# Token statistics of an encoder block by ScalarE from token-major copies, in place of squares on GpSimd and sums on VectorE

## The chip, the cores and the metric

One Trainium2 chip, one program on all 8 cores, no communication between them. The metric is the device time in microseconds (us) of the slowest core. Engines are TensorE (PE in the rows, PEld is its weight load), VectorE (DVE), ScalarE (ACT), GpSimd (POOL) and SyncE (SP), which here only issues DMAs.

## The reference, cut to what matters

```python
def _rmsnorm(x, w):
    y = x * lax.rsqrt(jnp.mean(x * x, axis=-1, keepdims=True) + RMS_EPS)
    return y * w
...
u = _rmsnorm(h, attn_norm_w)                  # h = x: 1024 tokens x 1024
proj = einsum('bsd,de->bse', u, w_in)         # split into qa ka va hq hff hfb hi hg
y_na = neighbourhood attention of qa, ka, va  # 8 heads, window 8 x 16 on a 16 x 64 grid
y_hg = bidirectional gated linear recurrence  # 4 heads, gates from hff, hfb
h = h + einsum('bse,ed->bsd', concat(y_na, y_hg), w_out)
u = _rmsnorm(h, mlp_norm_w)
h = h + einsum('bsf,fd->bsd', square(relu(einsum(u, w_up))), w_down)
```

All is float32. The change is about `mean(x * x)` of the first norm alone: one number for each token.

## The kernel before

Each core owns 128 tokens, and computes for them everything. For the recurrence it also needs keys, gates and values of the other 896 tokens, and for the attention keys and values of a window of 576 tokens. So it loads x feature-major (features on partitions) in three sets: its own 128 tokens, the 896 others in groups of 512, 256 and 128, and, later, the window in two halves of 288. The norm's weights are put on x when it is split into a high and a low part (`tokens_hi` L658 on ScalarE, `tokens_lo` L933 on VectorE); the factor 1/rms of a token is put on the results of the products, either along the free dimension from a tile that has it on every partition (`rs_oth`, `rs_own`, `rs_win`) or as a column with one token a partition (`rs_col`).

A product is three matmuls: high times high, high times low, low times high (`product`, L1223 to L1225 in the rows). Weights come as 56 panels of 1 MB. ScalarE makes the high half of each (`panel_hi` L650), and VectorE or GpSimd the low half (`split_lo` L531, L534 in the rows). Panel 0 is wM 0, 1 is wM 1, 2 is w2 0, 3 is hv 0, 4 is w2 1, 5 is w1 0, 9 is wm 1, 13 is hq 1, 14 is hg 0, 16 is hg 1. GpSimd splits panels 3, 6, 8, 16 and later ones, VectorE the others named here.

TensorE works through a list of 92 units (L68): g4 0, g4 1, oM 0, g4 2, g4 3, oM 1, g2 0, hv 0, tM 0, g2 1, tM 1, hv 1, g1 0, hv 2, g1 1, t1 0, hv 3, t1 1, om 0, hv 4, om 1, tm 0, hv 5, hv 6, tm 1, hv 7, then q 0, q 1, tq 0, hq 0, tq 1, hq 1, thq 0, hg 0, thq 1, k 0, k 1 and so on through attention, the output projection and the MLP. g4 are gate projections of the 512 group, g2 and g1 those of the smaller groups, oM and om those of the own tokens, hv values. Every engine has a loop over the same list and does its part of each unit in that order: no engine can take a later unit's work first. On ScalarE the part of g4 and g2 is `gate` (L697, three activations, after VectorE's `gate_input` L953), that of oM, om and g1 is `own_gate` (L726), and panels are split ahead of chosen units: panel 4 before oM 0, panel 5 before g2 0.

The statistics: GpSimd squares half of the pieces of the 512 group, ScalarE the other half (L664), VectorE adds them up (`sum_squares` L947). GpSimd squares and adds the other groups and the window (`square_tokens` L608), in the window with one large square of ScalarE (L858). TensorE's `statistics(j)` (L1230) multiplies the sums, with features still on the partitions, by a matrix of 1/1024: this gives the mean on every partition, and by a second set of small matmuls the columns. ScalarE's `roots(j)` (L672) takes logarithm and exponential of both. j is 0 behind g4 2, 1 behind oM 1, 2 behind hg 0 (L1525). TensorE's statistics wait for `x_sum_pool` and `x_sum_dve`, and for the roots of the set before.

SP issues the loads in one order (L560 to L570): the pieces of panel 0 and the 512 group in turn, own tokens, panel 1, constants, the 256 group, panel 2, the 128 group, panel 3, masks, then panels 4 and up, each behind a wait until its buffer is free. The window's loads stand behind hv 7.

Of the kernel before, what the change touches and what calls it, by code (L numbers as in the profile page):

```python
# [21 lines left out]
ALU = mybir.AluOpType  # L22
ACT = mybir.ActivationFunctionType
# [3 lines left out]
P = 128  # L27
# [119 lines left out]
SQUARED_BY_EACH = KT // 2  # L147
# [69 lines left out]
SQUARES_BEFORE = next(n for n in LO_BY_POOL if n >= BASE_HI and LAST_UNIT[BEFORE_IN_HI[n]] >= UNIT[("hv", 7)])  # L217
# [3 lines left out]
def hybrid_block(nc, panels, x_own, x_oth, x_win, x_tok, consts, lev_masks, na_mask, na_bias, out):  # L221
    ctx = ExitStack()
    with ctx:
# [283 lines left out]
        def x_sum_place(b):  # L507
            kind, t0, n, _ = X_BLOCKS[b]
            return {"g": rs_oth, "o": rs_own, "w": rs_win}[kind][:, t0:t0 + n]

        STATS = (
            ((1, 1), ((rs_oth[:, 0:512], bank[6], 0),),
             [(t, rs_oth[:, P * t:P * t + P]) for t in range(4)] + [(7, rs_own[:, :])]),
            ((3, 1), ((rs_oth[:, 512:768], bank[6], 0),), [(t, rs_oth[:, P * t:P * t + P]) for t in range(4, 7)]),
            ((5, 1), ((rs_win[:, 0:KHALF], bank[6], 0), (rs_win[:, KHALF:KEYS], bank[7], 0)),
             [(8 + t, rs_win[:, a:a + n]) for t, (a, n) in enumerate(KEY_TILES)]),
        )
        COL0 = 320  # L520
        ALL_ROWS, LAST_KEYS = slice(0, P), slice(0, KEY_TILES[4][1])
        COL_TILES = (((ALL_ROWS, 0, 4), (ALL_ROWS, 7, 8)), ((ALL_ROWS, 4, 7),), ((ALL_ROWS, 8, 12), (LAST_KEYS, 12, 13)))
# [21 lines left out]
        def _(sp):  # L544
# [19 lines left out]
            sp.dma_start(cst[:, 0:C_NW], consts[:, 0:C_NW]).then_inc(const_load, 16)  # L564
            load_x(B_2)
            load_panel(2)
            load_x(B_1)
            load_panel(3)
            sp.dma_start(lev_mask[:, :, :].rearrange("p n i -> p (n i)").bitcast(I32), lev_masks).then_inc(mask_load, 16)
            sp.dma_start(key_mask[:, :].bitcast(I32), na_mask).then_inc(mask_load, 16)  # L570
            for n in range(4, len(PANELS)):
                if n == WINDOW_BEFORE:

                    sp.wait_ge(proj_done, UNIT[("hv", 7)] + 1)
                    load_x(B_WIN)
                    load_x(B_WIN + 1)
# [15 lines left out]
        def _(pool):  # L592
            own = [0]

            def step(ins):
                ins.then_inc(pool_own, 1)
                own[0] += 1
                pool.wait_ge(pool_own, own[0])

            def square_major(b):  # L600

                pool.wait_ge(x_load[b], 16)
                for j, k in enumerate(range(*X_BLOCKS[b][3])):
                    if k % 2:
                        raw = x_part(b, 0)[:, j, :]
                        pool.tensor_tensor(sq_major[:, k, :], raw, raw, ALU.mult).then_inc(x_sq_pool, 1)

            def square_tokens(b):  # L608

                n = X_BLOCKS[b][2]  # L610
                sq = sq_win[:, b - B_WIN, :, :] if b >= B_WIN else sq_rest[:, :, 0:n]
                if b >= B_WIN:
                    pool.wait_ge(*freed(UNIT[("g2", 1)]))
                if b > B_WIN:
                    pool.wait_ge(x_sq_act, SQUARED_BY_EACH + 1)
# [12 lines left out]
            for b in range(FIRST_PIECES):
                square_major(b)
# [1028 lines left out]
```

## Time and profile before

| | |
|---|---|
| median of 3 runs | 415.64 us (415.43 to 415.83) |
| span of the profiled execution, slowest core (core 0) | 413.9 us |
| spans of the 8 cores | 408.3 to 413.9 us |
| TensorE matmul busy | 355.0 us (86%) |
| VectorE busy | 290.8 us (70%) |
| ScalarE busy | 228.6 us (55%) |
| GpSimd busy | 172.3 us (42%) |
| read from HBM | 68.64 MB |

The profiled execution has no time of its own beside its span, first to last instruction of a core; the medians of runs contain what lies around the span too. Busy time counts an instruction from its start to its end, also while it is blocked by another engine. In the rows, the times of a timeline are the start from the span's start and the duration, in us; in brackets stands the idle time of the engine just before it, and what ended it.

### The profile page before, as it was taken

What the parts mean: (1) busy time and instruction counts of PE and PEld (TensorE: products, weight loads), DVE (VectorE), ACT (ScalarE), POOL (GpSimd) and SP (SyncE); (2) the same over time, 40 slices, a digit from 0 to 9 for tenths busy, and PEclk for the clock granted to TensorE, in tenths of its full rate; (3) what the DMA queues carried; (4) which work ended last, traced back from release to release, by engine and by line L of the source; (5) the groups of instructions that cost most, each with busy time, mean ns of one, the idle gap of its engine ahead of it and who ended that gap; (6) DMA issues with size and microseconds to landing.
All of it is one profiled execution on the core that took longest, in us unless ns stands there. A gap on an engine that the chain in (4) does not pass through costs nothing.

```text
span 413.9 us, 6083 instructions; the slowest of 8 cores (408.3 to 413.9 us)
## 1 busy us (share of the span) xinstructions
PE 355.0 (86%) x2420; PEld 326.7 (79%) x2420; DVE 290.8 (70%) x306; ACT 228.6 (55%) x356; POOL 172.3 (42%) x56
## 2 busy tenths in 40 slices
PE   4879949989999975799689899999897499599996
PEld 1657849989999965688589799999896399489984
DVE  1689996925970239979997738121769959968993
ACT  2668239299774378624525345343696357457730
POOL 0369910043100098508500300014939579946840
PEclk9599969999999996969899999998999699979999
DMA  6996022222620596502203228019999989949301
GB/s 110 317 292 241 13 91 101 103 101 103 204 101 2 131 321 241 205 0 103 101 2 119 70 67 272 4 57 292 325 338 328 384 269 312 345 177 290 139 0 51
DMA packets 16380, 69.55 MB, mean 168 GB/s; under 512 B 1504, under 2 KB 6368, under 8 KB 9312
## 3 DMA queue, kind: packets, MB, share of 16 engines
q1 hardware_dynamic: 15344, 67.37, 49.0%
q10 hardware_dynamic: 1008, 1.80, 1.7%
q8 instruction: 19, 0.31, 0.3%
q14 instruction: 9, 0.07, 0.1%
HBM read 68.64 MB, written 0.52 MB: 167 GB/s over the span
## 4 chain that ended last, share of the span: by engine, by line
PE 26%; DVE 22%; ACT 3%; issue 2%; DVEq 0%; ACTq 0%
DVE w_lo L534 8%; DVE a_tok L1192 7%; PE bank L1223 6%; PE bank L1225 6%; PE bank L1224 6%; PE bank L1465 3%; ACT w_hi L656 2%; PE wide L1440 1%; DVE far_keys L1028 1%; PE bank L1456 1%; DVE k_both L1201 1%; DVE kT L1063 1%; DVE aT L1105 1%; PE wide L1484 1%; DVE queries L1031 1%
## 5 line engine op out<-in xcount | busy, mean ns | idle before, releaser
L534 POOL TENSOR_TENSOR w_lo<-w_raw,w_hi 128x2048 fp32r<-128x2048 f32 x24 | 125.5, 5237 | 168.5 <-ACT w_hi L656 168.4
L534 DVE TENSOR_TENSOR w_lo<-w_raw,w_hi 128x2048 fp32r<-128x2048 f32 x31 | 92.6, 2992 | 29.4 <-ACT w_hi L656 29.4
L656 ACT ACTIVATE w_hi<-w_raw 128x2048 fp32r<-128x2048 f32 x55 | 103.4, 1912 | 4.3 <-DMA w_raw<-panels 2.5
L1192 DVE TENSOR_TENSOR a_tok<-a_tok 128x256 f32<-128x256 f32 x16 | 35.4, 2214 | 11.7 <-ACT a_tok L897 11.6
L1223 PE MATMUL bank<-w_hi,xg_hi 128*128 128x256 f32 x128 | 36.7, 287 | 2.4 <-DVE w_lo L534 2.4
L1223 PE MATMUL bank<-w_hi,xo_hi 128*128 128x256 f32 x96 | 28.7, 298 | 10.2 <-DVE w_lo L534 7.9
L1223 PE MATMUL bank<-w_hi,uT 128*128 128x256 f32 x128 | 36.3, 283 | 0.5 <-DVE uT L1100 0.5
L1224 PE MATMUL bank<-w_lo,xg_hi 128*128 128x256 f32 x128 | 36.2, 283 | 0.0
L1225 PE MATMUL bank<-w_hi,xg_lo 128*128 128x256 f32 x128 | 36.2, 283 | 0.0
L1225 PE MATMUL bank<-w_hi,uT 128*128 128x256 f32 x128 | 35.9, 281 | 0.0
L1224 PE MATMUL bank<-w_lo,uT 128*128 128x256 f32 x128 | 35.9, 280 | 0.0
L1223 PE MATMUL bank<-xg_hi,w_hi 128*128 128x512 f32 (+1 forms) x64 | 24.2, 378 | 12.5 <-DVE xg_lo L944 6.3
L1223 PE MATMUL bank<-w_hi,aT 128*128 128x512 f32 x64 | 28.1, 439 | 0.0
L1223 PEld LDWEIGHTS bank<-w_hi,xo_hi 128*128 128x128 f32 x96 | 19.0, 198 | 11.1 <-ACT own_tok L733 6.4
L1225 PE MATMUL bank<-w_hi,xo_lo 128*128 128x256 f32 x96 | 27.7, 288 | 0.0
L1224 PE MATMUL bank<-w_lo,xo_hi 128*128 128x256 f32 x96 | 27.7, 288 | 0.0
L1223 PEld LDWEIGHTS bank<-w_hi,xg_hi 128*128 128x128 f32 x128 | 24.5, 192 | 2.6 <-issue 2.6
L1224 PE MATMUL bank<-w_lo,aT 128*128 128x512 f32 x64 | 26.4, 412 | 0.0
L1225 PE MATMUL bank<-w_hi,aT 128*128 128x512 f32 x64 | 26.4, 412 | 0.0
L1223 PEld LDWEIGHTS bank<-xg_hi,w_hi 128*128 128x128 f32 x64 | 13.6, 212 | 16.0 <-issue 6.7
L1223 PEld LDWEIGHTS bank<-w_hi,uT 128*128 128x128 f32 x128 | 24.1, 188 | 1.2 <-DVE uT L1100 0.7
L1223 PE MATMUL bank<-xw_hi,w_hi 128*128 128x288 f32 x64 | 21.7, 338 | 3.5 <-DVE xw_lo L944 3.5
(208 smaller groups left out, 989.3 us busy)
## 6 DMA issues: line engine op xcount, KB each, us to landing
w_raw<-panels SPq DMA_DIRECT2D x55, 1024.0 KB, 8.4
xw_raw<-x_win SPq DMA_DIRECT2D x2, 1152.0 KB, 11.0
xg_raw<-x_oth SPq DMA_DIRECT2D x4, 512.0 KB, 11.7
bias<-na_bias ACTq DMA_DIRECT2D x6, 288.0 KB, 3.1
xg_raw<-x_oth SPq DMA_DIRECT2D x1, 1024.0 KB, 18.2
w_raw<-panels SPq DMA_DIRECT2D x3, 256.0 KB, 11.5
bias<-na_bias SPq DMA_DIRECT2D x2, 288.0 KB, 10.0
xg_raw<-x_oth SPq DMA_DIRECT2D x2, 256.0 KB, 8.9
```

Of the source, the lines that this page charges most:

```text
L534: eng.tensor_tensor(w_lo[SLOT[n]][:, :], w_raw[SLOT[n]][:, :], w_hi[HI_SLOT[n]][:, :].bitcast(F32), ALU.subtract).then_inc(done, 1)
L656: act.activation(w_hi[HI_SLOT[n]][:, :], w_raw[SLOT[n]][:, :], ACT.Copy).then_inc(w_hi_done, 1)
L1028: step(dve.tensor_tensor(changing(far_keys[:, :], n), changing(near(n), n), changing_factor(n), ALU.mult))
L1031: dve.tensor_tensor(q, q, query_factor(n), ALU.mult).then_inc(lev_moved, 1)
L1063: ins = dve.scalar_tensor_tensor(kT[:, p, KHALF * half:KHALF * half + KHALF], qk_raw[:, j % 2, :], cst[:, C_QK + 1:C_QK + 2], qk_sq[:, j % ...
L1105: dve.tensor_tensor(aT[:, j % 2, 1, :], bank[6 + j % 2][:, 0:256], aT[:, j % 2, 0, :].bitcast(F32), ALU.subtract).then_inc(aT_lo, 1)
L1192: dve.tensor_tensor(a, a, a, ALU.mult).then_inc(a_sq_done, 1)
L1201: dve.tensor_scalar(g_sig_in[:, :], g_out[:, :], GATE_MIN, None, ALU.max).then_inc(g_clamped, 1)
L1223: pe.matmul(dst, a[0], b[0], start=first, stop=False)
L1224: pe.matmul(dst, a[0], b[1], start=False, stop=False)
L1225: return pe.matmul(dst, a[1], b[0], start=False, stop=last)
L1465: ins = pe.matmul(bank[3][:, 64 * h:64 * h + 64], pT[0:n, h, t, :], v_win[0:n, t, 64 * h:64 * h + 64], start=t == 0, stop=t == 4)
```

## The change

The host also gives x token-major, 13 tiles of 128 tokens x 1024 features: tiles 0 to 6 are the other tokens, 7 the own tokens, 8 to 12 the window (the last one 64 tokens). SP loads tiles 0 to 3 and 7 behind the constants, 4 to 6 behind panel 3, and one of 8 to 12 ahead of each of panels 5 to 9; tile 8 waits until tiles 4 to 6 are squared. ScalarE squares a tile with the sum along the free dimension in one instruction, straight into its column of `rs_col`, and takes the roots of the columns alone. TensorE then spreads columns over rows: the column, broadcast as the one operand, times the identity. ScalarE copies the result from PSUM into the row tiles. GpSimd's squares and sums, VectorE's sums and ScalarE's squares of the pieces are gone.

```diff
+        ROWS_OF = ((0, 1, 2, 3, 7), (4, 5, 6), (8, 9, 10, 11, 12))
+        COL_RANGES = (((0, 4), (7, 8)), ((4, 7),), ((8, 12), (12, 13)))
+        BROADCAST = ((0, 1, 2, 3), (4, 5), (8, 9, 10, 11, 12))
+ROWS_BEFORE = {5 + i: 8 + i for i in range(5)}
+SQUARES_IN = {("hv", 1): (8, 9), ("om", 0): (10,), ("hv", 5): (11,), ("hv", 6): (12,)}
...
+            def load_rows(t):
+                j = next(j for j in range(3) if t in ROWS_OF[j])
+                if t == ROWS_OF[2][0]:
+                    sp.wait_ge(rows_squared, rows_count(ROWS_OF[1][-1]))
+                n = rows_valid(t)
+                sp.dma_start(rows_in(t)[0:n, :], x_rows[t, 0:n, :]).then_inc(rows_load[j], 16)
...
             load_panel(1)
             sp.dma_start(cst[:, 0:C_NW], consts[:, 0:C_NW]).then_inc(const_load, 16)
+            for t in ROWS_OF[0]:
+                load_rows(t)
             load_x(B_2)
             load_panel(2)
             load_x(B_1)
             load_panel(3)
+            for t in ROWS_OF[1]:
+                load_rows(t)
...
             for n in range(4, len(PANELS)):
+                if n in ROWS_BEFORE:
+                    load_rows(ROWS_BEFORE[n])
...
-            for b in range(FIRST_PIECES):
-                square_major(b)
-            square_tokens(B_OWN)
-            square_tokens(B_2)
-            square_tokens(B_1)
             for n in LO_BY_POOL:
-                if n == SQUARES_BEFORE:
-                    square_tokens(B_WIN)
-                    square_tokens(B_WIN + 1)
+                if n == ZERO_BEFORE:
                     pool.wait_ge(part_done, 3)
                     pool.memset(qz[:, :, :], 0.0).then_inc(qz_zero, 1)
                 split_lo(pool, n, w_lo_pool)
...
-                    if b < B_OWN and (k0 + k) % 2 == 0:
-                        act.activation(sq_major[:, k0 + k, :], x_part(b, 0)[:, k, :], ACT.Square).then_inc(x_sq_act, 1)
...
+            def square_rows(t):
+                j = next(j for j in range(3) if t in ROWS_OF[j])
+                act.wait_ge(rows_load[j], 16 * (len(ROWS_OF[j]) if j < 2 else t - 7))
+                n = rows_valid(t)
+                act.activation(rows_in(t)[0:n, :], rows_in(t)[0:n, :], ACT.Square,
+                               accum_out=rs_col[0:n, t:t + 1]).then_inc(rows_squared, 1)
+
+            def column_roots(j):
+                act.wait_ge(rows_squared, rows_count(ROWS_OF[j][-1]))
+                for a, e in COL_RANGES[j]:
+                    n = rows_valid(a)
+                    cols = rs_col[0:n, a:e]
+                    step(act.activation(cols, cols, ACT.Ln, scale=1.0 / D, bias=eps_col[0:n, 0:1]))
+                    act.activation(cols, cols, ACT.Exp, scale=-0.5).then_inc(rs_cols, 1)
+
+            def take_rows(j):
+                act.wait_ge(stat_done, j + 1)
...
+                    n = P * len(BROADCAST[j])
+                    act.activation(rs_oth[:, 512 * j:512 * j + n], wide[:, 0, 0:n], ACT.Copy).then_inc(rs_done, 1)
...
             panel_hi(1)
+            for t in ROWS_OF[0]:
+                square_rows(t)
+            column_roots(0)
             tokens_hi(B_2)
             panel_hi(2)
+            take_rows(0)
             tokens_hi(B_1)
             panel_hi(3)
-            roots(0)
...
                 elif kind in ("oM", "om", "g1"):
+                    if (kind, i) == ("oM", 1):
+                        for t in ROWS_OF[1]:
+                            square_rows(t)
+                        column_roots(1)
                     own_gate(u)
                     if (kind, i) == ("oM", 1):
-                        roots(1)
+                        take_rows(1)
...
-                        act.activation(sq_win[:, 1, :, :], x_part(B_WIN + 1, 0), ACT.Square).then_inc(x_sq_act, 1)
...
+                for t in SQUARES_IN.get((kind, i), ()):
+                    square_rows(t)
+                if (kind, i) == ("hv", 7):
+                    column_roots(2)
                 if STATISTICS_AFTER.get((kind, i)) == 2:
-                    roots(2)
+                    take_rows(2)
...
-            sum_squares(sq_major, rs_oth[:, 0:512])
...
             def statistics(j):
 
-                pe.wait_ge(x_sum_pool, STATS[j][0][0])
-                pe.wait_ge(x_sum_dve, STATS[j][0][1])
+                pe.wait_ge(rs_cols, sum(len(r) for r in COL_RANGES[:j + 1]))
...
-                for src, b, c in STATS[j][1]:
-                    pe.matmul(b[:, c:c + src.shape[1]], d_mean, src, start=True, stop=True)
-                for t, src in STATS[j][2]:
-                    ins = pe.matmul(bank[7][0:src.shape[1], COL0 + 2 * t:COL0 + 2 * t + 2], src, d_mean[:, 0:2], start=True, stop=True)
+                for i, t in enumerate(BROADCAST[j]):
+                    n = rows_valid(t)
+                    dst = wide[:, i // 4, P * (i % 4):P * (i % 4) + n]
+                    ins = pe.matmul(dst, rs_col[0:n, t:t + 1].to_broadcast([n, P]), ident[0:n, 0:n], start=True, stop=True)
                 ins.then_inc(stat_done, 1)
```

## Rows read from the trace of the kernel before

**Rows 1.** Timeline of TensorE: the matmuls that ended its waits behind 50 us
```profile
57.16 0.58 PE L1223 MATMUL bank<-xg_hi,w_hi 128*128 128x256 f32 x1 [6.23 <-DVE keys L969]
...
84.53 0.36 PE L1223 MATMUL bank<-w_hi,xg_hi 128*128 128x256 f32 x1 [2.42 <-DVE w_lo L534]
...
114.72 0.35 PE L1223 MATMUL bank<-w_hi,xo_hi 128*128 128x256 f32 x1 [1.70 <-DVE w_lo L534]
...
159.59 0.55 PE L1223 MATMUL bank<-w_hi,xo_hi 128*128 128x256 f32 x1 [6.22 <-DVE w_lo L534]
...
176.89 0.58 PE L1223 MATMUL bank<-xw_hi,w_hi 128*128 128x288 f32 x1 [3.46 <-DVE xw_lo L944]
```

**Rows 2.** Timeline of VectorE and GpSimd, 43 to 58 us
```profile
43.02 11.29 DVE L944 SCALAR_TENSOR_TENSOR xg_lo<-xg_raw,cst,xg_hi 128x256 fp32r<-128x256 f32 x8
...
49.05 4.58 POOL L534 TENSOR_TENSOR w_lo<-w_raw,w_hi 128x2048 fp32r<-128x2048 f32 x1
...
54.23 2.28 DVE L534 TENSOR_TENSOR w_lo<-w_raw,w_hi 128x2048 fp32r<-128x2048 f32 x1
...
56.43 0.68 DVE L969 TENSOR_TENSOR keys<-bank,rs_oth 128x512 f32<-128x512 f32 x1
...
57.49 2.18 DVE L944 SCALAR_TENSOR_TENSOR xg_lo<-xg_raw,cst,xg_hi 128x128 fp32r<-128x128 f32 x8
```

**Rows 3.** DMA issues, us to landing; then windows: ..., granted clock, DMA share, GB/s
```profile
cst<-consts SPq DMA_DIRECT2D x1, 260.0 KB, 14.9
...
27.50:30.00 2.50, 0.25 (x2) 0.20 (x2) 2.50 (x8) 0.02 (x1) 0.70 (x2) 1.00 0.92 280
...
35.00:37.50 2.50, 2.50 (x13) 2.07 (x12) 2.46 (x2) 2.50 (x6) 2.50 (x2) 1.00 0.97 382
```

**Rows 4.** Timeline of ScalarE, 30 to 44 us
```profile
30.54 3.31 ACT L665 ACTIVATE xg_hi<-xg_raw,cst 128x256 fp32r<-128x256 f32 x8 [3.02 <-DMA xg_raw<-x_oth]
...
36.22 2.43 ACT L665 ACTIVATE xg_hi<-xg_raw,cst 128x128 fp32r<-128x128 f32 x8
...
42.91 0.26 ACT L679 ACTIVATE rs_col<-wide,eps_col 128x4 f32<-128x4 f32 x1
...
43.74 0.20 ACT L680 ACTIVATE rs_col<-rs_col 128x1 f32<-128x1 f32 x1
```

**Rows 5.** Timeline of ScalarE at the first score exponential
```profile
218.56 0.78 ACT L791 ACTIVATE probs<-probs,s_min 128x576 f32<-128x576 f32 x1 [3.00 <-DVE s_min L1076]
...
219.34 0.43 ACT L780 ACTIVATE qk_sq<-qk_raw 128x288 f32<-128x288 f32 x1
```

**Rows 6.** Timeline of ScalarE through the gates, 60 to 70 us
```profile
60.77 0.63 ACT L687 ACTIVATE keys<-keys 128x512 f32<-128x512 f32 x1 [1.06 <-DVE keys L971]
...
62.73 1.90 ACT L656 ACTIVATE w_hi<-w_raw 128x2048 fp32r<-128x2048 f32 x1
...
64.53 0.40 ACT L687 ACTIVATE own_tok<-own_tok 128x256 f32<-128x256 f32 x1
...
69.71 0.40 ACT L687 ACTIVATE own_tok<-own_tok 128x256 f32<-128x256 f32 x1
```

**Rows 7.** Timeline of GpSimd and VectorE, 188 to 194 us
```profile
188.17 4.60 POOL L534 TENSOR_TENSOR w_lo<-w_raw,w_hi 128x2048 fp32r<-128x2048 f32 x1 [14.75 <-ACT w_hi L656]
...
188.30 4.79 DVE L1063 SCALAR_TENSOR_TENSOR kT<-qk_raw,cst,qk_sq 128x288 f32<-128x288 f32 x1
...
193.18 0.46 DVE L1045 TENSOR_TENSOR qk_raw<-bank,rs_win 128x288 f32<-128x288 f32 x1
```

**Rows 8.** Timeline of VectorE, ScalarE and GpSimd in the window stage
```profile
155.11 7.65 DVE L534 TENSOR_TENSOR w_lo<-w_raw,w_hi 128x2048 fp32r<-128x2048 f32 x2 [5.27 <-ACT w_hi L656]
...
156.33 1.91 ACT L656 ACTIVATE w_hi<-w_raw 128x2048 fp32r<-128x2048 f32 x1 [1.25 <-DMA w_raw<-panels]
...
167.67 5.75 POOL L534 TENSOR_TENSOR w_lo<-w_raw,w_hi 128x2048 fp32r<-128x2048 f32 x1 [3.22 <-ACT w_hi L656]
...
168.89 7.86 DVE L944 SCALAR_TENSOR_TENSOR xw_lo<-xw_raw,cst,xw_hi 128x288 fp32r<-128x288 f32 x8
```

More of the change, by code:

```diff
@@ L214, in first_after, with hybrid_block @@
     return next(n for n in range(BASE_SLOTS, len(PANELS)) if BEFORE_IN_SLOT[n] is not None and LAST_UNIT[BEFORE_IN_SLOT[n]] >= UNIT[unit])
-SQUARES_BEFORE = next(n for n in LO_BY_POOL if n >= BASE_HI and LAST_UNIT[BEFORE_IN_HI[n]] >= UNIT[("hv", 7)])
+ZERO_BEFORE = next(n for n in LO_BY_POOL if n >= BASE_HI and LAST_UNIT[BEFORE_IN_HI[n]] >= UNIT[("hv", 7)])
+ROWS_BEFORE = {5 + i: 8 + i for i in range(5)}
+SQUARES_IN = {("hv", 1): (8, 9), ("om", 0): (10,), ("hv", 5): (11,), ("hv", 6): (12,)}
 WINDOW_BEFORE, BIAS_BEFORE = first_after(("hv", 7)), first_after(("hq", 1))
-def hybrid_block(nc, panels, x_own, x_oth, x_win, x_tok, consts, lev_masks, na_mask, na_bias, out):
+def hybrid_block(nc, panels, x_own, x_oth, x_win, x_rows, x_tok, consts, lev_masks, na_mask, na_bias, out):
     ctx = ExitStack()
@@ L505, in x_part, with rows_in, rows_valid, rows_count @@
             return t[:, k0:k1, t0:t0 + n]
[L507 to L522, printed above, removed]
+        ROWS_OF = ((0, 1, 2, 3, 7), (4, 5, 6), (8, 9, 10, 11, 12))
+        COL_RANGES = (((0, 4), (7, 8)), ((4, 7),), ((8, 12), (12, 13)))
+        BROADCAST = ((0, 1, 2, 3), (4, 5), (8, 9, 10, 11, 12))
+        def rows_in(t):
+            if t < 4:
+                return rows_major[:, t, :]
+            return rows_near[:, t - 4, :] if t < 8 else rows_win[:, t - 8, :]
+        def rows_valid(t):
+            return KEY_TILES[4][1] if t == 12 else P
+        def rows_count(t):
+            order = [m for tiles in ROWS_OF for m in tiles]
+            return order.index(t) + 1
         def wait_panel(eng, n):
@@ L670, in inverse_root @@
                 act.activation(dst, dst, ACT.Exp, scale=-0.5).then_inc(done, 1)
-            def roots(j):
-                act.wait_ge(stat_done, j + 1)
-                jobs = [(dst, b[:, c:c + dst.shape[1]], eps_col[:, 0:1]) for dst, b, c in STATS[j][1]]
-                for rows, a, e in COL_TILES[j]:
-                    jobs.append((rs_col[rows, a:e], bank[7][rows, COL0 + 2 * a:COL0 + 2 * e:2], eps_col[rows, 0:1]))
-                for dst, src, eps in jobs:
-                    step(act.activation(dst, src, ACT.Ln, bias=eps))
-                    ins = act.activation(dst, dst, ACT.Exp, scale=-0.5)
-                    if dst is jobs[-1][0]:
-                        ins.then_inc(rs_done, 1)
-                    else:
-                        step(ins)
+            def square_rows(t):
[12 more added lines that the diff above has]
+            def take_rows(j):
+                act.wait_ge(stat_done, j + 1)
+                if j == 2:
+                    act.wait_ge(*freed(UNIT[("g2", 1)]))
+                    act.activation(rs_win[:, 0:512], wide[:, 0, :], ACT.Copy).then_inc(act_own, 1)
+                    own[0] += 1
+                    act.activation(rs_win[:, 512:KEYS], wide[:, 1, 0:KEYS - 512], ACT.Copy).then_inc(rs_done, 1)
+                else:
+                    n = P * len(BROADCAST[j])
+                    act.activation(rs_oth[:, 512 * j:512 * j + n], wide[:, 0, 0:n], ACT.Copy).then_inc(rs_done, 1)
             def logistic(t):
@@ L856, in _ @@
                         tokens_hi(B_WIN)
-                        act.wait_ge(x_load[B_WIN + 1], 16)
-                        act.activation(sq_win[:, 1, :, :], x_part(B_WIN + 1, 0), ACT.Square).then_inc(x_sq_act, 1)
                 elif kind == "tq":
@@ L945, in tokens_lo @@
                                              x_part(b, 1)[:, j, :].bitcast(F32), ALU.mult, ALU.subtract).then_inc(x_lo_done, 1)
-            def sum_squares(sq, dst):
-                for m in (4, 2):
-                    step(dve.tensor_tensor(sq[:, 0:m, :], sq[:, 0:m, :], sq[:, m:2 * m, :], ALU.add))
-                dve.tensor_tensor(dst, sq[:, 0, :], sq[:, 1, :], ALU.add).then_inc(x_sum_dve, 1)
             def gate_input(u):
@@ L1647 @@
             "panels": _np.stack(stack), "x_own": turned(own), "x_oth": turned(others), "x_win": turned(window),
+            "x_rows": _np.concatenate([x[others], x[own], x[window], _np.zeros((13 * P - S - KEYS, D), _np.float32)]).reshape(13, P, D),
             "x_tok": _np.ascontiguousarray(x[own]), "consts": _np.ascontiguousarray(_np.concatenate(consts, axis=1)),
```

51 lines of the change are left out of this document (7 added, 44 removed).

## The prediction

> **What bounds the kernel now.** I read the table of cores first: core 0 is the slowest, and all times here are from its span of 413.9 us. The page then shows TensorE busy for 86% of the span, so what a change is worth is what it does to TensorE's few idle stretches. I went to TensorE's timeline and kept each matmul that had to wait [rows 1]. There are five behind the first 50 us: 6.23 us ahead of the unit g2 0 (start 57.16), 2.42 us ahead of g1 0, 1.70 us ahead of om 1, 6.22 us ahead of hq 1 and 3.46 us ahead of k 1. Each ends on VectorE. The reader is to see that between those places TensorE runs without a gap: a delay put in ahead of g2 0 is only won back where one of these waits stands. Then I read ScalarE and VectorE over the first 70 us. GpSimd's squares and VectorE's sums hold up VectorE there: eight splits of the second token block take 11.29 us [rows 2], though eight of half the size take 2.18 us when GpSimd rests. That is the cost which the change takes away. But after the change ScalarE, not VectorE, has to deliver, so I follow ScalarE.
>
> **The first rows on DMA.** Five tiles of 512 KB (2.62 MB) are put on SP's queue behind the constants and ahead of the second token block, panel 2, the third block and panel 3. The constants land 14.9 us after their issue at 11.58, at 26.5 [rows 3]. The queue moves 280 GB/s in one stretch and 382 GB/s in another [rows 3]; 2.62 MB cost 9.4 or 6.9 us. I take 7.9, between them, since pieces of 4 KB lie between the small pieces of the first stretch and the panels of the second. The tiles are in at 34.4, and all that stands behind them is 7.9 us later: the second block, used at 30.54 when it came [rows 4], at 38.4, panel 3 by about 46.5.
>
> **ScalarE's chain.** It is an in-order engine and had waited for the second block anyway. A square with its sum is not in the trace. The nearest row is the score exponential with an accumulator: 576 elements, from 218.56 to the next instruction at 219.34, 0.78 us [rows 5]. The 2048-element copy takes 1.90 and the 512-element exponential 0.63 us [rows 6], 0.83 ns an element; 448 elements more make 1.15 us a tile. Bounds: 0.95 (half the 2048 copy, no accumulator) to 1.25. Now in order: five squares 5.75 us, to 40.2. The roots of the columns are today's four small instructions, 42.91 to 43.94 [rows 4], 1.0 us: 41.2. The second block's eight copies take 3.3: 44.5. Panel 2's copy takes 1.8 (62.73 to 64.53 [rows 6]): 46.3. The 512-column copy from PSUM, in place of two root instructions over 512 columns, 0.6: 46.9. Third block 2.4 [rows 4]: 49.2. Panel 3, 1.8: 51.0. The squares removed from the first pieces (four of 0.63 us) give nothing back: ScalarE waited for DMA after them. The gates of g4 0 then start at 51.0, where they start at 57.66 today.
>
> **GpSimd against VectorE.** GpSimd loses all its squares, and its first work is now the low half of panel 3, right behind ScalarE's copy: 51.0, for 4.58 us [rows 2]. VectorE begins on panel 2 at 46.3: 2.2 us, then the g4 0 input 1.06 us, to 49.6, then eight splits of the third block (2.1 us) [rows 2]. Five are done at 51.0. What happens then is in [rows 7]: GpSimd starts at 188.17, a VectorE operation with two tiles of SBUF starts at 188.30 and takes 4.79 us where it has 0.50 to do, while the one that reads PSUM passes in 0.46 us. So three splits stand until 55.6; g4 1's input is complete at 57.4 instead of 52.8. The Trainium skill, SBUF — State Buffer, section "SBUF: two separate sides", has this as an exclusive lock held for the whole instruction, by which whichever starts first makes the other block fully. By that rule this step costs what the row says; if the two engines shared the port instead, half of the 4.4 us would go and the sum below would be 2 us smaller. The rule speaks against the change at this place, and the trace agrees (4.79 us).
>
> **The new wait.** TensorE's statistics(1) today asks only for sums that GpSimd has made by then; the roots come later. After the change it waits for the third count of the column roots, and ScalarE issues those in its unit oM 1, behind the gates g4 0 to g4 3, panel 4 and the own gate of oM 0. From the start of g4 1's gate to that point is 60.77 to 69.71, 8.94 us [rows 6]: 57.4 becomes 66.3. Three squares 3.45, roots 0.5, two broadcasts on TensorE 0.3 (cheaper than what they replace): g2 0 starts at 70.6. Today 57.16. **First term: +13.4 us.** Behind statistics(1) on TensorE stands everything: g2 0, hv 0, tM 0, g2 1. ScalarE and VectorE have caught up by then, so the two waits behind it vanish. g1 0 waits today for a low half that VectorE makes after its scan; the scan now starts at about 66.3 where it started at 69.87, while TensorE comes 13 us later: −2.42. om 1 likewise: −1.70. Panel 5's load is moved behind ScalarE's squares of tiles 4 to 6 (69.8) and one tile; it lands near 76, while ScalarE may only copy it when g2 0 ends, near 78: no cost. If that slack went, each us of it would be a us at g1 0, 18 us later. Tiles 9 to 12 each put 1.4 us ahead of a panel that ScalarE copies 5 us or more after its place comes free: nothing. Squares of tiles 8 to 12 and the last column roots, 6.8 us, fall where ScalarE, busy for 55% of the span, waits for TensorE's units: nothing. At statistics(0) TensorE stands from about 35.5 to 41.3; g4 3 and oM 1 still end by 52, before 70. The first matmul behind the 6.23 us wait takes 0.58 us, the one behind 2.42 us takes 0.36 [rows 1]: the slower pace after a long wait is paid today already, no new term.
>
> **The window stage.** It starts from hv 7 as before, bound by its loads. Two panel splits of VectorE take 7.65 us from 155.11 [rows 8], with GpSimd adding squares beside them; alone they are 2 x 2.28 us, but panel 14 is only there at 158.2 (156.33 plus 1.91 [rows 8]), so VectorE is through at 160.4 instead of 162.7: −2.3. GpSimd's panel 16 at 167.67 still blocks the second half's splits (7.86 us [rows 8]), so the 2.3 is kept, not enlarged; bounds 0 and 3.5 (the whole wait before k 1). ScalarE's one big square (2.1 us) and TensorE's longer statistics(2) go too, both beside waits. From k 1 on VectorE's order is unchanged: no term.
>
> **Sum.** +13.4 − 2.42 − 1.70 − 2.3 = +7.0 on 413.9, 420.9 us. Around the span lie 415.64 − 413.9 = 1.7 us, the median against this profile: **422.6 us**. With the low ends (6.9 us for the rows, 0.95 a tile, 3.5 won in the window) it is 418.8; with the high ends (9.4, 1.25, 0) about 427.
>
> **The rivals.**
> **The block misses.** If GpSimd starts panel 3 only when g4 1's input is through, or g4 1's pieces slip past it, 4.4 us of the first term go: 418.2. For it: VectorE needs to be only 1.8 us earlier or ScalarE's copy of panel 3 that much later (a late panel 3). Against: ScalarE has 4.75 us between panel 2 and panel 3, VectorE 6.5 us, whatever the DMA does. Chance 0.15.
> **Faster.** The three blocks on VectorE's chain behind k 1 (12.4 us; the first is [rows 7], decided by 0.13 us) fall apart when VectorE comes 2.3 us earlier against GpSimd: if the operation with 0.5 us to do is first, GpSimd waits instead. It decides when two of them, 8.6 us, go: 422.6 − 8.6 = 414.0. Against: two panels stand back to back on GpSimd there, so the next operation is caught instead. Chance 0.09, with one block and a low first term making no difference, 0.06 (about 415.6).
> **More than I count.** The load of panel 5, bound to ScalarE's squares, becomes the wait before g1 0, or new blocks appear where the engines now run in step: one block, 4.4 us, on top: 427. For it: the release is now later than today by 20 us. Against: the slack above. Chance 0.14.
> That the change does not do what it says I leave out: the sums and squares are gone from the code.
>
> **How the numbers follow.** Chances: my forecast 0.56, block misses 0.15, more 0.14, no difference 0.06, faster 0.09. A measurement of this kernel tells about 0.2% (0.8 us) from no change. Slower by more takes the forecast, the missed block and the larger case: 0.85. The likeliest case alone spans 419 to 426. The range for 8 in 10 takes in the missed block with its low ends and part of the larger case: 416.5 to 427.
>
> **What would show it.** Right: TensorE's wait ahead of statistics(1) or g2 0 grows to 15 us and more, released by ScalarE's column roots; g2 0 starts near 70; ScalarE's five squares start near 34 and take near 1.15 us each; one split of the third block takes over 4 us beside GpSimd's panel 3; no wait before g1 0 and om 1; hv 7 about 9 us later than today. Wrong: g2 0 before 62, or a wait before g1 0 on DMA, or a shift at hv 7 that is gone by k 1. If g2 0 starts before 57, the whole argument on ScalarE's order is wrong.

## The result, and the profile after

The changed kernel takes 421.91 us (median of 4 runs, 421.79 to 427.88) beside 415.74 us for the kernel before on the same chip: 1.0152 times as long, 95% interval 1.0133 to 1.0171, or 6.2 us more. A second measurement on another chip gave 1.0217 (1.0154 to 1.0281). In some runs of several kernels here a pair of cores or a die was granted a lower TensorE clock, and ratios leave out most runs that this lengthened while medians of single kernels do not, so where the two differ I go by the ratio.

The table of cores, of the profile after:

```profile
core 0: 412.0 us, clock 0.942
core 1: 418.5 us, clock 0.927
core 2: 412.2 us, clock 0.937
core 3: 418.2 us, clock 0.931
core 4: 420.0 us, clock 0.923
```

The slowest core is now core 4 (before 412.7 us), no longer core 0. All rows below are of core 4 where nothing else is said. The page's first part:

```profile
PE 355.7 (85%) x2408; PEld 328.2 (78%) x2408; DVE 268.7 (64%) x303; ACT 235.3 (56%) x373; POOL 128.5 (31%) x29
...
HBM read 75.19 MB, written 0.52 MB: 180 GB/s over the span
```

VectorE has 22 us less to do and GpSimd 44 us less, ScalarE 7 us more, TensorE the same. 6.55 MB more are read. By busy time alone the change looks like a success. The cost is in the table of TensorE's waits (engine and line; what it waited for: us in total, times, longest):

```profile
PE wide L1223 <- ACT rs_col L657: 21.5, 2, 16.2
PE wide L1464 <- DVE a_tok L1173: 14.3, 5, 7.5
PE bank L1204 <- DVE w_lo L535: 6.9, 3, 5.3
...
PE bank L1399 <- DVE k_both L993: 0.7, 1, 0.7
```

The first row is new: both statistics wait for ScalarE's column roots. The row of a_tok, which belongs to the second half, is as before (14.4 us there). TensorE's timeline behind 39 us has these waits up to hq 1, and beside them one of 0.22 us behind om 1; the rows without brackets mark the start of g2 0 and the first matmul behind hv 7:

```profile
39.55 2.08 PE L1223 MATMUL wide<-cst,rs_col 128*128 128x128 f32 x8 [5.29 <-ACT rs_col L657]
...
68.14 1.22 PE L1223 MATMUL wide<-cst,rs_col 128*128 128x128 f32 x4 [16.22 <-ACT rs_col L657]
69.01 0.56 PE L1204 MATMUL bank<-xg_hi,w_hi 128*128 128x256 f32 x1
...
123.28 0.36 PE L1204 MATMUL bank<-w_hi,xo_hi 128*128 128x256 f32 x1 [0.78 <-DVE w_lo L535]
...
148.59 0.61 PE L1376 MATMUL wide<-h_v,keys 128*128 128x128 f32 x4
...
166.48 0.55 PE L1204 MATMUL bank<-w_hi,xo_hi 128*128 128x256 f32 x1 [5.29 <-DVE w_lo L535]
```

The 6.23 us ahead of g2 0 [rows 1] have become 16.22 us ahead of statistics(1), and g2 0 starts at 69.01. The wait before g1 0 is gone. The one before om 1 is not: 0.78 us stand there at 123.28, and 0.78 to 0.81 on each of the eight cores. The one before hq 1 is there (5.29), and of the one before k 1 (3.46 [rows 1]) the 0.7 us for `k_both` are left. ScalarE's timeline tells how the 68.14 comes about:

```profile
33.21 1.06 ACT L647 ACTIVATE rows_major<-rows_major 128x1024 f32<-128x1024 f32 x1 [7.12 <-DMA rows_near<-x_rows]
34.18 0.18 ACT L647 ACTIVATION_READ_ACCUMULATOR rows_major<-rows_major 128x1 f32 x1
34.27 1.04 ACT L647 ACTIVATE rows_major<-rows_major 128x1024 f32<-128x1024 f32 x1
...
39.41 3.29 ACT L635 ACTIVATE xg_hi<-xg_raw,cst 128x256 fp32r<-128x256 f32 x8
...
49.03 0.61 ACT L672 ACTIVATE keys<-keys 128x512 f32<-128x512 f32 x1
...
55.39 0.63 ACT L672 ACTIVATE keys<-keys 128x512 f32<-128x512 f32 x1 [4.33 <-DVE keys L953]
...
64.31 1.04 ACT L647 ACTIVATE rows_near<-rows_near 128x1024 f32<-128x1024 f32 x1
...
67.88 0.20 ACT L657 ACTIVATE rs_col<-rs_col 128x3 f32<-128x3 f32 x1
...
76.82 1.92 ACT L628 ACTIVATE w_hi<-w_raw 128x2048 fp32r<-128x2048 f32 x1 [7.04 <-PE bank L1206]
```

The rows are in at 33.21 and the gates start at 49.03; g4 1's gate waits 4.33 us for VectorE. From there ScalarE has no gap up to the roots at 67.88: the three squares of the second set stand behind the gates of g4 0 to g4 3, panel 4 and the own gate of oM 0. Their data were not what they waited for: the third experiment below squares the same tiles at 50.68 without a wait for a DMA. Panel 5 (76.82) waited for TensorE, not for its load. What held VectorE is in its timeline and GpSimd's:

```profile
44.53 2.29 DVE L535 TENSOR_TENSOR w_lo<-w_raw,w_hi 128x2048 fp32r<-128x2048 f32 x1 [1.32 <-ACT w_hi L628]
...
47.80 6.50 DVE L932 SCALAR_TENSOR_TENSOR xg_lo<-xg_raw,cst,xg_hi 128x128 fp32r<-128x128 f32 x8
54.22 0.68 DVE L951 TENSOR_TENSOR keys<-bank,rs_oth 128x512 f32<-128x512 f32 x1
54.93 0.43 DVE L953 TENSOR_SCALAR keys<-keys 128x512 f32<-128x512 f32 x1
...
49.20 4.68 POOL L535 TENSOR_TENSOR w_lo<-w_raw,w_hi 128x2048 fp32r<-128x2048 f32 x1 [48.76 <-ACT w_hi L628]
```

Eight splits that take 2.18 us alone [rows 2] take 6.50 beside GpSimd's panel 3 (6.46 to 6.50 on the eight cores): 4.3 us of block. The Trainium skill, SBUF — State Buffer, section "SBUF: two separate sides", calls the pair of ports that these two engines share an exclusive lock for a whole instruction; by that rule a block ends when GpSimd's instruction does, and the trace agrees: GpSimd's instruction ends at 49.20 + 4.68 = 53.88, the blocked splits right behind it at 54.30.

In the window stage VectorE's timeline no longer has a split beside a squaring GpSimd:

```profile
163.93 2.29 DVE L535 TENSOR_TENSOR w_lo<-w_raw,w_hi 128x2048 fp32r<-128x2048 f32 x1 [5.04 <-ACT w_hi L628]
167.43 2.29 DVE L535 TENSOR_TENSOR w_lo<-w_raw,w_hi 128x2048 fp32r<-128x2048 f32 x1 [1.21 <-ACT w_hi L628]
169.64 3.52 DVE L932 SCALAR_TENSOR_TENSOR xw_lo<-xw_raw,cst,xw_hi 128x288 fp32r<-128x288 f32 x8
...
178.71 5.21 DVE L1039 SCALAR_TENSOR_TENSOR qz<-qk_raw,cst,qk_sq 64x256 f32<-64x256 f32 x2
```

Against 7.65 us for the two panels [rows 8]. GpSimd's panel 16 still blocks VectorE once, but now at the two `qz` operations (5.21 us), where it was at the splits (7.86 [rows 8]).

Since cores differ, I took the start of three instructions on every core, before and after, and their means over the 8 cores. "State parts" is TensorE's first matmul behind q 0, right after hv 7 (148.59 above); "queries" is VectorE's operation that opens the stage behind k 1.

| mean over the cores, us | g2 0 | state parts | queries |
|---|---|---|---|
| before | 55.23 | 137.82 | 175.45 |
| after | 68.58 | 147.99 | 181.88 |
| shift | +13.35 | +10.16 | +6.43 |

So: 13.35 us are lost ahead of g2 0, 3.2 won back between g2 0 and hv 7, and 3.7 won in the window stage.

### The profile page after: what moved, and what is told of

Read it like the earlier page. It is cut to its first block, busy times and chain, and to the rows that moved or that the text cites. A ratio compares the mean times of both kernels' runs of the same rounds, so it can differ in the third digit from the quotient of the medians.

```text
span 420.0 us, 6004 instructions; the slowest of 8 cores (412.0 to 420.0 us)
## 1 busy us (share of the span) xinstructions
PE 355.7 (85%) x2408; PEld 328.2 (78%) x2408; DVE 268.7 (64%) x303; ACT 235.3 (56%) x373; POOL 128.5 (31%) x29
## 4 chain that ended last, share of the span: by engine, by line
PE 28%; DVE 19%; ACT 3%; issue 2%; DVEq 0%; ACTq 0%
DVE w_lo L535 8%; PE bank L1204 7%; PE bank L1206 7%; PE bank L1205 7%; DVE a_tok L1173 6%; PE bank L1445 3%; ACT w_hi L628 2%; PE wide L1420 2%; DVE far_keys L1010 1%; PE bank L1436 1%; DVE k_both L1182 1%; PE bank L1399 1%; DVE kT L1045 1%; PE wide L1464 1%; PE bank L1411 1%
## 5 line engine op out<-in xcount | busy, mean ns | idle before, releaser
L535 POOL TENSOR_TENSOR w_lo<-w_raw,w_hi 128x2048 fp32r<-128x2048 f32 x24 | 127.4, 5316 | 238.3 <-ACT w_hi L628 238.3
L535 DVE TENSOR_TENSOR w_lo<-w_raw,w_hi 128x2048 fp32r<-128x2048 f32 x31 | 89.6, 2892 | 34.5 <-ACT w_hi L628 34.5
L932 DVE SCALAR_TENSOR_TENSOR xg_lo<-xg_raw,cst,xg_hi 128x512 fp32r<-128x512 f32 (+2 forms) x24 | 15.5, 705 | 16.2 <-ACT xg_hi L635 16.2
L1205 PEld LDWEIGHTS bank<-w_lo,uT 128*128 128x128 f32 x128 | 24.2, 189 | 0.6
```

The lines of the kernel that those rows point to most:

```text
L535: eng.tensor_tensor(w_lo[SLOT[n]][:, :], w_raw[SLOT[n]][:, :], w_hi[HI_SLOT[n]][:, :].bitcast(F32), ALU.subtract).then_inc(done, 1)
L932: dve.scalar_tensor_tensor(x_part(b, 2)[:, j, :], x_part(b, 0)[:, j, :], norm_w(k), x_part(b, 1)[:, j, :].bitcast(F32), ALU.mult, ALU.subt ...
L1205: pe.matmul(dst, a[0], b[1], start=False, stop=False)
```

## The experiments

Each is compared with the kernel before on the same chip (415.92 us in the first four, 415.97 us in the last three), and its edit is made on the changed kernel where nothing else is said. To compare with the change as well, a ratio stands beside its 1.0152, and the mean start of statistics(1) over the 8 cores beside its 67.7 us.

**Statistics(1) behind g2 1.** If TensorE's order alone made the cost, asking for the roots later should give it all back.

```diff
-STATISTICS_AFTER = {("g4", 2): 0, ("oM", 1): 1, ("hg", 0): 2}
+STATISTICS_AFTER = {("g4", 2): 0, ("g2", 1): 1, ("hg", 0): 2}
...
                 if kind in ("g4", "g2"):
+                    if (kind, i) == ("g2", 0):
+                        take_rows(1)
                     gate(u)
...
-                    if (kind, i) == ("oM", 1):
-                        take_rows(1)
```

> TensorE's statistics(1) is moved from behind oM 1 to behind g2 1, and ScalarE takes its result ahead of the gate of g2 0; nothing else. Theory A (the order on ScalarE: TensorE stands ahead of g2 0 only because the roots of tiles 4 to 6 come behind four gates): the 16 us wait behind oM 1 is gone, g2 0 starts at 52 to 53 and not at 68, and a wait of 1 to 4 us comes up ahead of g1 0, because panel 5's load still hangs on the squares of tiles 4 to 6; median 409 to 413 us, below the kernel before. Theory B (traffic: 6.8 MB more of loads and 14 us more of ScalarE's work are what costs): g2 0 starts earlier but the time is lost again in the next 50 us; 418 to 422 us.

Measured: 0.9877 (0.9815 to 0.9938), which is 410.8 us; the median of all five runs is 418.8. g2 0 starts at 50.5 in the mean (52 to 53 expected), and state parts at 138.0, 10 us earlier than in the change. Of the 16 us wait 0.30 is left on the slowest core, but a new one of 8.37 us stands ahead of g1 0. TensorE's and ScalarE's timelines:

```profile
68.17 0.71 PE L1223 MATMUL wide<-cst,rs_col 128*128 128x128 f32 x4 [0.30 <-ACT rs_col L657]
...
84.08 0.55 PE L1204 MATMUL bank<-w_hi,xg_hi 128*128 128x256 f32 x1 [8.37 <-DVE w_lo L535]
```
```profile
67.91 0.21 ACT L657 ACTIVATE rs_col<-rs_col 128x3 f32<-128x3 f32 x1
...
78.18 1.91 ACT L628 ACTIVATE w_hi<-w_raw 128x2048 fp32r<-128x2048 f32 x1 [8.78 <-DMA w_raw<-panels]
```

The wait that the prediction held for hidden, panel 5's load bound to ScalarE's squares, is real: once TensorE no longer stands at statistics(1), the load is what it waits for. I had expected 1 to 4 us there. Over the cores the wait ahead of g1 0 is 3.6 to 3.9 us on cores 0, 3, 4 and 6 and 7.5 to 8.4 on cores 1, 2, 5 and 7, so one core of each pair (0 and 1, 2 and 3 and so on) gets panel 5 some 4 us later than the other; the section on the hardware has more of this.

**GpSimd's panel 3 behind the gates.** The block by itself.

```diff
                     pool.memset(qz[:, :, :], 0.0).then_inc(qz_zero, 1)
+                if n == 3:
+                    pool.wait_ge(*freed(UNIT[("g4", 3)]))
                 split_lo(pool, n, w_lo_pool)
```

> GpSimd waits with the low half of panel 3 until VectorE has taken g4 3. Theory A with the block: the third block's eight splits on VectorE take 2.2 us instead of 6.5, g4 1's gate starts at about 51 instead of 55.4, g2 0 about 4.3 us earlier; hv 0 may wait a little for panel 3; median 417 to 419 us. If the block is paid anywhere else instead, or the two engines share the port: 421 to 423 us.

Measured: 1.0018 (0.9990 to 1.0045), median 417.86. VectorE and GpSimd on its slowest core:

```profile
47.83 2.19 DVE L934 SCALAR_TENSOR_TENSOR xg_lo<-xg_raw,cst,xg_hi 128x128 fp32r<-128x128 f32 x8
...
54.99 5.29 DVE L535 TENSOR_TENSOR w_lo<-w_raw,w_hi 128x2048 fp32r<-128x2048 f32 x1 [1.24 <-ACT w_hi L630]
...
53.37 4.76 POOL L535 TENSOR_TENSOR w_lo<-w_raw,w_hi 128x2048 fp32r<-128x2048 f32 x1 [52.93 <-DVE keys L953]
```

The splits take 2.19 us, and the block has moved to panel 4's split (5.29 instead of 2.29), which ScalarE's chain does not wait for. Statistics(1) start at 63.1, 4.6 us earlier; state parts 4.5 us earlier. So the block is worth 4.6 us here (4.4 in the prediction), since it lies on ScalarE's chain.

**The second set's squares ahead of the gates.**

```diff
             panel_hi(3)
+            for t in ROWS_OF[1]:
+                square_rows(t)
+            column_roots(1)
...
-                    if (kind, i) == ("oM", 1):
-                        for t in ROWS_OF[1]:
-                            square_rows(t)
-                        column_roots(1)
                     own_gate(u)
```

> ScalarE squares tiles 4 to 6 and takes their roots right behind the copy of panel 3, ahead of all gates; nothing else. Theory A: TensorE stands behind oM 1 for 2 to 4 us instead of 16, g2 0 at 54 to 56; the gates start 3.5 to 4.5 us later but VectorE has by then passed GpSimd's panel 3, so they run without a gap; no wait ahead of g1 0; median 407 to 412 us, below the kernel before by 4 us or more. Theory B: 418 us and more, since loads and work are all still there.

Measured: 0.9853 (0.9802 to 0.9904), median 410.79: 6 us faster than the kernel before by the ratio, 5 by the medians. TensorE on the slowest core:

```profile
54.54 0.71 PE L1222 MATMUL wide<-cst,rs_col 128*128 128x128 f32 x4 [1.48 <-ACT rs_col L657]
...
80.74 0.35 PE L1203 MATMUL bank<-w_hi,xg_hi 128*128 128x256 f32 x1 [2.04 <-DVE w_lo L535]
```

Statistics(1) start at 53.1 in the mean, 14.6 us earlier than in the change, and wait 1.5 to 3.0 us over the cores (2 to 4 expected). g2 0 starts at 53.6. VectorE's splits are still blocked here (6.51 us beside GpSimd), and it costs nearly nothing: the next gate waits 0.52 us, because ScalarE has the squares to do meanwhile. A wait of 2.04 us is back ahead of g1 0, where I expected none: the kernel before has one there too (2.42 [rows 1]). Ahead of om 1 all eight cores wait 2.2 us (the kernel before 0.8 to 1.8).

**Squares of 128 features instead of 1024.** The squares' duration apart from their place. The sums leave out seven eighths of the features, so every token's factor is another than the reference's.

```diff
-                act.activation(rows_in(t)[0:n, :], rows_in(t)[0:n, :], ACT.Square,
+                act.activation(rows_in(t)[0:n, 0:128], rows_in(t)[0:n, 0:128], ACT.Square,
```

> Each square with its sum goes over 128 of the 1024 features only (the sums leave out seven eighths, so every norm factor is wrong); the loads stay whole. Each of the 13 squares is 0.7 to 0.75 us shorter, eight of them on the chain to g2 0. Theory A: g2 0 is 5 to 6 us earlier, less 0 to 1 where the copies of the second block or of panel 2 now wait for their load; median 416 to 418 us. If the loads alone set the chain: 2 us or less, 420 us.

Measured: 1.0045 (0.9996 to 1.0093), which is 417.8 us; the median of all ten runs is 420.3. Statistics(1) start at 61.7, 6.0 us earlier; a square takes 0.29 us instead of 1.04, and eight times 0.75 is that 6.0. Fifteen us of TensorE's wait stay on the slowest core (15.50): it is the place in ScalarE's order that costs, more than the squares. VectorE's and GpSimd's rows on core 0:

```profile
45.88 2.19 DVE L932 SCALAR_TENSOR_TENSOR xg_lo<-xg_raw,cst,xg_hi 128x128 fp32r<-128x128 f32 x8
47.98 0.68 DVE L951 TENSOR_TENSOR keys<-bank,rs_oth 128x512 f32<-128x512 f32 x1
48.70 4.01 DVE L953 TENSOR_SCALAR keys<-keys 128x512 f32<-128x512 f32 x1
...
47.57 4.85 POOL L535 TENSOR_TENSOR w_lo<-w_raw,w_hi 128x2048 fp32r<-128x2048 f32 x1 [47.12 <-ACT w_hi L628]
```

Here the splits are through 0.5 us after GpSimd starts, and the block catches g4 1's own input two instructions later: 4.01 us where it takes 0.43. That is so on five cores (4.01 to 4.08); on the other three the splits themselves are caught, at 6.43. So it isn't enough for VectorE to be a little earlier.

**The change once more**, to see how far chips differ.

> The changed kernel as it is, beside the kernel before on the chip that runs the others of this group. A repeat of the result: 421 to 423 us, ratio 1.013 to 1.017. It is the yardstick for the runs on a chip of their own; a ratio below 1.01 would mean that the differences between the experiments and the changed kernel have to be read from these ratios alone.

Measured: 1.0217 (1.0154 to 1.0281), above the 1.013 to 1.017 expected. Of the four runs the lowest, 421.6 us, is the first result again; it is 1.0135 of 415.97. The other three (425.6 to 429.0) have cores with a granted clock of 0.869 to 0.883, and one of them is in the ratio. In the profile of the lowest, core 0 is the slowest (419.8 us), with statistics(1) waiting 17.24 us.

**The window's squares cut, in the kernel before.** The one gain by itself. GpSimd squares two of eight pieces of the first half, ScalarE one of the second, and GpSimd adds once for each half; so the factors of the window's tokens are not the reference's.

```diff
+                elif b == B_WIN:
...
+                    for half in range(2):
+                        raw = x_part(b, 0)[:, KT // 2 * half, :]
+                        pool.tensor_tensor(sq[:, half, :], raw, raw, ALU.mult).then_inc(x_sq_pool, 1)
...
-                        act.activation(sq_win[:, 1, :, :], x_part(B_WIN + 1, 0), ACT.Square).then_inc(x_sq_act, 1)
+                        act.activation(sq_win[:, 1, 0:1, :], x_part(B_WIN + 1, 0)[:, 0:1, :], ACT.Square).then_inc(x_sq_act, 1)
```

> The kernel before, with the window's squares cut down: GpSimd squares two of the eight feature pieces of the first half, ScalarE one of the second half, and GpSimd adds once for each (the window's norm factors leave out the other features and are wrong). This is the change's window part alone, with its loads and squares at no cost. By the third term of the sum: hq 1 starts 2.2 us earlier after hv 7, VectorE is through with its two panels in 2 x 2.3 us instead of 7.65, k 1 is 2 to 3.5 us earlier, and that stays to the end: 412.5 to 414 us. By the rival (the window stage is bound by its loads, and what VectorE wins it waits for): k 1 less than 1 us earlier, 415 to 416 us.

Measured: 0.9910 (0.9874 to 0.9946), median 412.69: 3.7 us faster by the ratio, 3.3 by the medians. State parts start where they did (137.9 in the mean, 137.8 in the kernel before), queries are 3.5 us earlier, and the cores end 5.0 us earlier in the mean. VectorE's rows on the slowest core look like those of the change, from 154.75 on:

```profile
154.75 2.29 DVE L534 TENSOR_TENSOR w_lo<-w_raw,w_hi 128x2048 fp32r<-128x2048 f32 x1 [5.65 <-ACT w_hi L668]
157.63 2.29 DVE L534 TENSOR_TENSOR w_lo<-w_raw,w_hi 128x2048 fp32r<-128x2048 f32 x1 [0.59 <-ACT w_hi L668]
159.84 3.52 DVE L956 SCALAR_TENSOR_TENSOR xw_lo<-xw_raw,cst,xw_hi 128x288 fp32r<-128x288 f32 x8
...
169.02 5.25 DVE L1069 SCALAR_TENSOR_TENSOR qz<-qk_raw,cst,qk_sq 64x256 f32<-64x256 f32 x2
```

**A load semaphore for each tile**, on top of the third experiment: ScalarE squares a tile when it is there, and not when five are.

```diff
-        rows_load, rows_squared, rs_cols = [sem(f"rows_load{j}") for j in range(3)], sem("rows_squared"), sem("rs_cols")
+        rows_load, rows_squared, rs_cols = [sem(f"rows_load{j}") for j in range(13)], sem("rows_squared"), sem("rs_cols")
...
-                sp.dma_start(rows_in(t)[0:n, :], x_rows[t, 0:n, :]).then_inc(rows_load[j], 16)
+                sp.dma_start(rows_in(t)[0:n, :], x_rows[t, 0:n, :]).then_inc(rows_load[t], 16)
...
-                act.wait_ge(rows_load[j], 16 * (len(ROWS_OF[j]) if j < 2 else t - 7))
+                act.wait_ge(rows_load[t], 16)
```

> The version with the roots of tiles 4 to 6 ahead of the gates, and now ScalarE waits for each tile's own load instead of for all five: the squares run while the other tiles land. By theory A ScalarE's chain is the bound up to g2 0: four squares of 1.04 us leave it, statistics(0) runs at 36 to 37 instead of 41, g2 0 at 50 to 52 instead of 55; median 405 to 408 us. By theory B (the loads are the bound) the second block's copy then waits for its load, and the time is that of the version before, 410 to 411 us.

Measured: 0.9890 (0.9863 to 0.9918), median 410.52, not to be told from the third experiment and slower than the 405 to 408 expected. The edit does what it should: squares run from 24.87 on, g2 0 starts at 50.9 in the mean as expected, statistics(1) at 50.1 instead of 53.1, state parts at 134.7 instead of 137.1, queries at 168.4 instead of 171.0. The wait of theory B is there too, but small: the second block's copy waits 0.8 to 1.7 us for its load over the cores. The slowest core of the profile is one with a lower clock:

```profile
core 1: 402.9 us, clock 0.949
core 2: 404.2 us, clock 0.892
core 3: 408.2 us, clock 0.878
...
core 5: 403.2 us, clock 0.953
```

All six runs had a lowest clock of 0.875 to 0.886; the third experiment had that in one of four. Among the cores with a clock above 0.92, the last one ended at 403.2 to 407.2 us over the six runs, and at 407.2 to 409.9 over the four of the third experiment, 2.7 us later in the mean. So this version gains 2 to 3 us over the third in its stages and on those cores, and not in its time. Why the clock was lower in every run is open.

## Where the prediction was right, and where it was off

Forecast 422.6 us, measured 421.9, inside the range, and the sign was right. The main term held; two of the smaller terms were off in opposite directions, and one of the signs that the prediction named, no wait before om 1, did not come. The steps:

| step | predicted | measured |
|---|---|---|
| rows landed | 34.4 | 33.2 (core 4; 31.0 to 34.5 over the cores) |
| one square with its sum | 1.15 | 1.04 from start to start |
| gates start | 51.0 | 49.0 |
| block of VectorE's third-block splits | 4.4 | 4.3; 4.6 us by the second experiment |
| from g4 1's gate to the squares of tiles 4 to 6 | 8.94 | 8.92 |
| g2 0 | 70.6 | 69.0 on core 4, 68.6 in the mean |
| shift at g2 0 | +13.4 | +13.35 in the mean |
| waits that vanish | −4.12 | −2.2; −3.2 from g2 0 to hv 7 in all |
| hv 7 | about +9 | +10.2 in the mean |
| window stage | −2.3 (0 to −3.5) | −3.7 in the mean; −3.5 alone |
| on the slowest core's span | +7.0 | +6.1 |

**The chain on ScalarE** came out as worked out: rows, squares, the block, then gates, panel 4 and only then the squares that TensorE waits for. The new wait released by ScalarE's column roots, the one split group over 4 us, no wait before g1 0, and panel 5 without cost are all in the rows. Each time of the chain is 1.5 to 2 us earlier than I had it, from the load (1.2 us) and the squares (five times 0.11). That the shift still fits is partly luck: I took 57.16 of core 0 as today's start of g2 0, and the mean core starts at 55.23, so both ends were about 2 us late. The exact agreement of 13.4 and 13.35 is therefore no proof of each term; the experiments are, for two of them: 4.6 us for the block, 14.6 us for the order as a whole.

**Two broadcasts 0.3 us** was too small a term: they show as four matmul rows and take 0.87 us (68.14 to 69.01), and the first set's four broadcasts, eight rows, take 1.7.

**The waits that vanish** were over-sized, and one of them did not vanish. They were read from core 0 (2.42 and 1.70 [rows 1]); in the mean over the cores the kernel before has 1.93 and 1.26 us there. The first is gone, the second is 0.79 after, and the new wait of 0.22 us comes on top: 2.2 us won. The rest of the 3.2 us from g2 0 to hv 7 is, at least in part, the clock. On core 4 the granted clock is 0.50 (the lower of its two levels, 1.2 GHz) for 5.1 us from the start of g2 0 before, and for 3.9 us after, where the 0.87 us of statistics had run at it first; 1.2 us less at half clock is worth 0.6 us, and with the 2.2 us of waits that makes core 4's 2.8. The 2.42 us of the slowest core was the largest of the eight, not what each core has. Rows 1 are also not all of TensorE's waits behind 50 us: another of 1.03 us stands at 152.96, and 14.4 us in five waits for `a_tok` come behind k 1. The sum has no term for them, and a_tok's stayed at 14.3.

**The window term** was the most mis-sized: I took 2.3 for VectorE's two panels and let GpSimd's panel 16 block the splits as before. Measured are 3.5 to 3.7 us. After the change the second half's splits pass in 3.52 us and the block falls on `qz`. The two together take 8.6 us (175.28 to 183.92 on core 4) where they took 8.8 (168.89 to 177.65 on core 0), so the block is only moved; the extra gain lies ahead of it. The first half's splits had been slowed too (4.08 us from 162.69 on core 0, 3.52 after), 0.6 us that I had not counted. The rest, some 0.7 us, I can't put to a row. Nor does the gain end at queries, as the next paragraph shows.

**The slowest core** was taken to stay core 0. It went from 413.9 to 412.0 us while core 4 went from 412.7 to 420.0. Which core is last goes with the order of loads within a pair of cores (below). In the mean the cores end only 4.5 us later (411.3 before, 415.8 after): 1.9 us more are won behind queries, unevenly (core 0 3.5, core 4 none), nearly all of it ahead of the MLP's first matmul (+4.45 there). The kernel before with only the window's squares cut shows the same: 3.5 us earlier at queries, 5.9 at that matmul and 5.0 at the end. So those 1.9 us seem to belong to the window's squares as well; which instruction gives them is open. Against the forecast of +7.0, the mean core's +4.5 thus has 3.3 us more won by the window (3.7 and 1.9 for 2.3) and 0.9 less by vanishing waits. The metric moved by 6.1 because the slowest core also came to stand 4.2 us above the mean, where it stood 2.6 above it before. That 422.6 and 421.9 agree so well is in part luck.

**The rivals.** *The block misses* (418.2): it did not happen in the changed kernel, whose splits are caught on all eight cores, and even with the splits through (fourth experiment) the input two instructions later is caught; forced by a wait, it gives 1.0018, 416.7 us by the ratio. *More than I count* (427): its mechanism, panel 5's load bound to the squares, is real, 8.37 us in the first experiment, but in the changed kernel TensorE stands elsewhere when it would bite. *Faster* (414.0): the blocks behind k 1 did not fall apart; on core 4 they are 4.10, 4.22 and 4.68 us after and 4.78, 4.23 and 4.68 before, and the 1.9 us won behind queries are less than one of them. Faster is reached by another way, the order on ScalarE.

## What to carry to other kernels

Moving work to a less busy engine moves its results to a place in that engine's order; what it costs is what stands ahead of it there, if the bound engine waits for it. Here VectorE's and GpSimd's busy time fell by 22 and 44 us, ScalarE's rose by 7, and the kernel got 1.5% slower; with the same instructions ahead of the gates instead of behind them, it is 1.5% faster than the kernel before. When a wait hides another (here a load behind a semaphore of the squares), taking the first away shows the second: the slack has to be counted for the kernel that is aimed at, not for the one that is there. And read a wait on several cores before subtracting it.

## What the runs showed of the hardware

**Of two cores of a pair the later to ask waits longer.** All cores ask for the window's two halves (1152 KB each) at the end of hv 7, cores 4 and 5 3.1 us ahead of their state parts. ScalarE's first window copy after the change, first on core 5, then on core 4, which are a pair:

```profile
149.91 0.54 ACT L635 ACTIVATE xw_hi<-xw_raw,cst 128x288 fp32r<-128x288 f32 x1 [1.31 <-DMA xw_raw<-x_win]
```
```profile
153.62 0.53 ACT L635 ACTIVATE xw_hi<-xw_raw,cst 128x288 fp32r<-128x288 f32 x1 [3.67 <-DMA xw_raw<-x_win]
```

Core 5 is at state parts at 147.24 and copies its data 2.7 us later; core 4 is there at 148.59 and copies 5.0 us later. In all four pairs (0 and 1, 2 and 3, 4 and 5, 6 and 7) of the profile after, the earlier core waits 2.7 to 3.0 us and the later one 4.9 to 5.6; before, it is 2.7 to 3.3 and 5.5 to 6.7, with cores 0, 3, 4 and 7 late. A lead of 0.5 us is enough. In the seven profiles of the experiments it is the same: 2.6 to 3.1 us for the earlier core, 4.5 to 6.2 for the later one. Where two cores were within 0.3 us of each other both were late: 5.0 and 4.8 us for cores 4 and 5 with the window's squares cut, 5.0 and 4.7 for the same cores in the changed kernel's second profile, 4.7 and 4.5 for cores 2 and 3 with a semaphore for each tile. A long lead doesn't free the later core: in the first experiment, 5 to 7 us behind, it still waits 4.5 to 5.0 us. The Trainium skill, HBM Reference, section "Specifications (TRN2)", has the two cores of a pair share one memory domain's bandwidth; the rows of those three pairs agree, and the other rows show that the share is not even when one is ahead. The slowest core of the chip was the later one of its pair in every profile named here but the last, where the slowest core had the lowest clock. From these waits I estimate that an edit which moves one core's start by half a us can move the time by 2 us; no run here tests that by itself.

**A pair at a lower clock.** In the last experiment's profile cores 2 and 3 were granted 0.892 and 0.878 in the mean and the six others 0.949 to 0.953, and ended 1 and 5 us behind the slowest of those. Core 3's rows show 0.80 to 0.81 from 40 to 180 us, those of core 1 on the same die 0.83 to 1.00.

**GpSimd's block reaches single-input operations.** In the run with small squares VectorE's `TENSOR_SCALAR` on SBUF alone took 4.01 us beside GpSimd's split, and 0.43 without; the operation ahead of it, which reads PSUM, took 0.68 beside it as elsewhere.

**Reading the sum costs little.** Behind each square stands an accumulator read of 0.18 us, half of it beside the square: 1.04 us a tile of 1024 from start to start, and 0.29 us of 128.
